# Phase tables in two buffers, lag matrices copied ahead of a unit's sums, and a second gated unit in other PSUM banks

### Which function is being tuned?

```python
for layer in range(DEPTH):                         # DEPTH = 2
    hn = rmsnorm(hs, mix_norm[layer])
    z = hn @ w_in[layer]
    u_s5, x_lru, g_lru = z[..., :512], z[..., 512:1024], z[..., 1024:1536]
    gates = sigmoid(z[..., 1536:] + merge_bias[layer])      # 2 x 1024
    y_a = s5_branch(u_s5, ...) @ s5_w_proj[layer]
    y_b = rglru_branch(x_lru, g_lru, ...) @ lru_w_proj[layer]
    hs = hs + (gates[..., 0, :] * y_a + gates[..., 1, :] * y_b) @ w_out[layer]
    hs = hs + channel_mixer(rmsnorm(hs, ffn_norm[layer]))   # dense, or experts

def s5_branch(u, ...):      # 32 groups of 16 inputs, 64 complex states each
    dt = exp(log_dt)
    a = exp((lam_re + 1j * lam_im) * dt)
    bb = (a - 1) / lam * b
    s = scan(s_t = a * s_{t-1} + bb @ u_t)
    y = gelu(real(c @ s) + d_skip * u)
    return y * sigmoid(y @ w_glu + b_glu)                   # the gated units
```

### Which lines change?

GpSimd's phase tables alternate between two buffers, the ladder starts as soon as the first turn exists and takes each further turn as it comes (`turn_ready` counts to 7), and only the copy into `decay` waits for the rotation of the batch before. `swapped` takes the place of `rot2`. ScalarE copies the lag matrices (`tapsT`) before it waits for the unit and evicts its sums. The second gated unit puts its sums into `side`. The last batch is transposed one product earlier and regrouped one product earlier, ScalarE copies `zt` before it applies the Gelu to the half that came through memory, and a warm-up of the Gelu table is left out. The rest of the diff keeps the counts.

```diff
-ACC_MIX, ACC_FF = 24, 16
+ACC_MIX, ACC_FF = 23, 16
+SIDE_MIX = 5
...
-        phase = place("phase", [P, 2, GB, NC], at=f)
+        phases = place("phases", [P, 2, 2, GB, NC], at=f)
...
-        swapped = place("swapped", [P, GB, NC], at=f)
+        swapped = rot2
...
+        def glu_sums(g, i):
+
+            return side[:, 2 * i:2 * i + 2, :] if g else acc[:, i, :, :]
...
-                    if done:
-                        pool.wait_ge(rot_ready, done)
-                    else:
+                    phase = phases[:, b % 2]
+                    if done > 1:
+                        pool.wait_ge(rot_ready, done - 1)
+                    if not done:
                         pool.wait_ge(turn_ready, 1)
                     pool.wait_ge(m1t_ready, done + 1)
-                    col1 = lambda x: x[:, gs].unsqueeze(2).to_broadcast([P, GB, NC - 1])
-                    link(g.tensor_copy(decay[:, :, 1:NC], col1(mag8)))
                     link(g.tensor_copy(phase[:, :, :, 1], turn[:, :, 0, gs]))
                     k = 1
                     for i in range(1, 7):
                         k *= 2
                         n = min(k, NC - k)
+                        if not done:
+                            pool.wait_ge(turn_ready, i + 1)
...
-                        if i < 6:
-                            link(last)
-                    last.then_inc(tab_ready, 1)
+                        link(last)
+                    if done:
+                        pool.wait_ge(rot_ready, done)
+                    col1 = lambda x: x[:, gs].unsqueeze(2).to_broadcast([P, GB, NC - 1])
+                    g.tensor_copy(decay[:, :, 1:NC], col1(mag8)).then_inc(tab_ready, 1)
...
             def s5_last(l, n):
 
-                a.activation(warm[:, :], ones[:, 0:1], ACT.Gelu_apprx_tanh)
                 act.wait_ge(p3_done, n + 1)
...
-                act.wait_ge(y_in, 16 * (l + 1) * MT)
-                a.activation(yt3[0:GS, :, :], yt3[0:GS, :, :], ACT.Gelu_apprx_tanh).then_inc(y1_ready, 1)
                 act.wait_ge(zt_done, l + 1)
...
+                act.wait_ge(y_in, 16 * (l + 1) * MT)
+                a.activation(yt3[0:GS, :, :], yt3[0:GS, :, :], ACT.Gelu_apprx_tanh).then_inc(y1_ready, 1)
...
+                    b, part = slot_of(k)
+                    if part == 0:
+                        n = l * NB + b
+                        act.wait_ge(taps_done, n + 1)
+                        a.activation(tapsT[:, PADW - P:PADW], side[0:GS, 2, TAPS:TAPS + P], ACT.Copy)\
+                            .then_inc(taps_ready, 1)
                     if l or k > 2:
                         arrived(u0 + k)
...
-                        act.wait_ge(taps_done, n + 1)
-                        a.activation(tapsT[:, PADW - P:PADW], side[0:GS, 2, TAPS:TAPS + P], ACT.Copy)\
-                            .then_inc(taps_ready, 1)
                         act.wait_ge(p1_done, n + 1)
...
-                        a.activation(live(l, gt[:, i, :]), summed(l, acc[:, i, :, :]), ACT.Sigmoid,
-                                     bias=col("b_glu", l, 2 * v + i)).then_inc(acc_free[i], 1)
+                        a.activation(live(l, gt[:, i, :]), summed(l, glu_sums(v, i)), ACT.Sigmoid,
+                                     bias=col("b_glu", l, 2 * v + i)).then_inc((side_free if v else acc_free)[i], 1)
...
+                v.nop().then_inc(turn_ready, 1)
                 for k in range(1, 7):
                     link_square(turn[:, 0, k, :], turn[:, 1, k, :], turn[:, 0, k - 1, :], turn[:, 1, k - 1, :])
-                v.nop().then_inc(turn_ready, 1)
+                    v.nop().then_inc(turn_ready, 1)
...
-                         between={2: lambda: turn_last(l), 5: lambda: regroup_last(l)} if k == U_IN - 1 else None)
+                         between={1: lambda: turn_last(l), 4: lambda: regroup_last(l)} if k == U_IN - 1 else None)
...
                 for g in range(U_GLU):
-                    free(0, a1 + g)
-                    free(1, a1 + g)
+                    if g == 0:
+                        free(0, a1)
+                        free(1, a1)
                     unit(u0 + U_IN + g, [(4 * i + k, i, y1h[:, k, :], y1l[:, k, :], k == 0, k == MT - 1)
                                          for k in range(MT) for i in range(2)],
-                         before={2 * k: (y1l_ready, l * MT + k + 1) for k in range(MT)} if g == 0 else None, short=l)
+                         before={2 * k: (y1l_ready, l * MT + k + 1) for k in range(MT)} if g == 0 else None, short=l,
+                         sums=[glu_sums(g, i) for i in range(2)])
```

More of the change, by code:

```diff
@@ L594, in _ @@
                         pool.dma_start(pbuf[:, b, :, :], s5m[l, b, :, :, :]).then_inc(pb_landed[b], 16)
-                link(g.memset(phase[:, 0, :, 0:1], 1.0))
-                link(g.memset(phase[:, 1, :, 0:1], 0.0))
+                link(g.memset(phases[:, :, 0, :, 0:1], 1.0))
+                link(g.memset(phases[:, :, 1, :, 0:1], 0.0))
                 link(g.memset(tapsT[:, 0:PADW - P], 0.0))
@@ L1326, in mixer @@
                         m = 2 * g + i
-                        dve.wait_ge(acc_free[i], a1 + g + 1)
+                        dve.wait_ge(*((side_free[i], l * SIDE_MIX + 1) if g else (acc_free[i], a1 + 1)))
                         if m >= 2:
@@ L1346, in mixer @@
                         dve.wait_ge(xl_ready, xh_at_mix(l) + m)
-                    freed, n = (side_free, l * DK // 2) if m % 2 else (acc_free, a0 + 16)
+                    freed, n = (side_free, l * SIDE_MIX + 1) if m % 2 else (acc_free, a0 + 15)
                     for i in range(2):
@@ L1869, in mixer @@
                         if m % 2 == 0:
-                            free(i, a0 + 16 + m // 2)
-                        elif l or m > 1:
-                            pe.wait_ge(side_free[i], l * DK // 2 + m // 2)
+                            free(i, a0 + 15 + m // 2)
+                        else:
+                            pe.wait_ge(side_free[i], l * SIDE_MIX + 1 + m // 2)
                     unit(u0 + U_IN + U_GLU + m,
@@ L1878, in mixer @@
                 for m in range(DK):
-                    free(m % 2, a0 + 20 + m // 2)
+                    free(m % 2, a0 + 19 + m // 2)
                     if m == 0:
```

### What does the profiler show before the change?

The page is one execution under the profiler, slowest core; times in us unless marked ns, Lnnn a source line. Parts: engine busy times, 40 slices in busy tenths (PEclk is TensorE's granted clock), DMA queues, the critical chain, the costliest instruction groups (busy, mean ns, idle before and its releaser), DMA issues. The chain is left out here.

```text
span 1781.3 us, 26935 instructions
## 1 busy us (share of the span) xinstructions
PE 1656.2 (93%) x10652; PEld 1474.0 (83%) x10652; DVE 1017.9 (57%) x1286; ACT 778.5 (44%) x949; POOL 361.5 (20%) x662
## 2 busy tenths in 40 slices
PE   5799989989999999998999989979999999999992
PEld 5798989989999999998887768757888777777872
DVE  7767375543332333324657656358656866965985
ACT  4254363233221222223353452237545755755772
POOL 7667550020000000004577620020000000000001
PEclk9899999999999999998999999989999999999996
DMA  4522222455223222224532222339856966976994
GB/s 158 115 80 79 77 66 84 144 183 207 83 95 95 84 88 89 95 84 138 123 92 77 76 74 83 108 119 414 306 195 237 376 225 233 384 260 221 366 368 159
DMA packets 99444, 291.24 MB, mean 163 GB/s; under 512 B 27376, under 2 KB 27504, under 8 KB 99200
## 3 DMA queue, kind: packets, MB, share of 16 engines
q1 hardware_dynamic: 84624, 245.43, 40.5%
q0 software_dynamic: 9504, 33.60, 5.3%
q10 hardware_dynamic: 5200, 10.64, 1.8%
HBM read 261.39 MB, written 28.24 MB: 163 GB/s over the span
## 5 line engine op out<-in xcount | busy, mean ns | idle before, releaser
L1728 PE MATMUL acc<-xh,wh 128*128 128x264 f32 (+1 forms) x1584 | 377.6, 308 | 6.1 <-DVEq L1364 2.2
L1144 DVE TENSOR_TENSOR mwl<-mraw,mwh 128x1024 fp32r<-128x1024 f32 x288 | 337.7, 1220 | 73.1 <-ACT mwh L1039 72.3
L1728 PE MATMUL acc<-xl,wh 128*128 128x264 f32 (+1 forms) x1584 | 369.7, 303 | 0.0
L1728 PE MATMUL acc<-xh,wl 128*128 128x264 f32 (+1 forms) x1584 | 368.7, 303 | 0.0
L1144 DVE TENSOR_TENSOR wl<-raw,wh 128x1024 fp32r<-128x1024 f32 x164 | 203.1, 1239 | 209.5 <-ACT wh L732 208.8
L1039 ACT ACTIVATE mwh<-mraw 128x1024 fp32r<-128x1024 f32 x288 | 288.3, 1053 | 62.2 <-PE acc L1993 32.9
L1728 PEld LDWEIGHTS acc<-xh,wh 128*128 128x128 f32 x1584 | 257.9, 191 | 21.3 <-issue 3.8
L1728 PEld LDWEIGHTS acc<-xh,wl 128*128 128x128 f32 x1584 | 256.0, 191 | 9.9
L1728 PEld LDWEIGHTS acc<-xl,wh 128*128 128x128 f32 x1584 | 256.3, 190 | 9.3
L732 ACT ACTIVATE wh<-raw 128x1024 fp32r<-128x1024 f32 x164 | 172.1, 1050 | 143.7 <-PE acc L1728 141.1
L1991 PE MATMUL acc<-mwh,xth 128*128 128x512 f32 x432 | 171.2, 396 | 8.0 <-ACT ytok L1105 5.4
(11 more groups left out here) (399 smaller groups left out, 2621.9 us busy)
## 6 DMA issues: line engine op xcount, KB each, us to landing
mraw<-in_W SPq DMA_DIRECT2D x288, 512.0 KB, 5.2
raw<-in_W SPq DMA_DIRECT2D x164, 512.0 KB, 3.5
xg_d<-zero POOLq DMA_DIRECT2D x15, 512.0 KB, 9.8
yg_d<-ytok POOLq DMA_DIRECT2D x9, 512.0 KB, 5.1
xt<-xg_d POOLq DMA_DIRECT2D x8, 512.0 KB, 8.3
pbuf<-in_s5m POOLq DMA_DIRECT2D x16, 192.0 KB, 3.2
yg_d<-zero POOLq DMA_DIRECT2D x5, 512.0 KB, 20.7
hs<-in_xT SPq DMA_DIRECT2D x8, 264.0 KB, 8.4
```

What stands on the lines that cost most here:

```text
L1144: return v.tensor_tensor(out, a, b, op)
L1728: ins = mm(out, w, x[:, t0:t1], start=first and i == 0, stop=last and i == 2)
```

### How long did it take before?

| | before |
|---|---|
| median of 3 runs | 1785.05 us |
| profiled execution | 1782.8 us, span 1781.3 us |
| PE busy | 1656.2 us (93%) |
| DVE busy | 1017.9 us (57%) |
| ACT busy | 778.5 us (44%) |
| POOL busy | 361.5 us (20%) |
| mean granted TensorE clock | 0.971 |

### What was predicted before the run?

TensorE was taken to bound the two mixers, its idle gaps being the winnable time. Gains of 9.4 + 7 + 4 + 3 = 23 us, less 8 us and 1 us added, net about 15 us: 1770 us, between 1757 and 1785.

### Faster or slower?

| | before | after |
|---|---|---|
| median | 1784.55 us (4 runs) | 1754.38 us (4 runs, 1752.58 to 1757.8) |
| profiled execution | 1782.8 us, span 1781.3 us | 1752.58 us, span 1751.1 us |
| PE busy, 10652 products | 1656.2 us | 1646.0 us |
| span less PE busy | 125.1 us | 105.1 us |
| mean granted TensorE clock | 0.971 | 0.979 |

(Busy, idle and clock are those of one execution each; in both kernels it took 1.8 us less than the median, and the granted clock of the changed kernel's other three was 0.976.)

What follows compares the result with a forecast made beforehand.

Steps and rivals of the forecast that it cites:

- the wait for the scan's state: TensorE in the mixers, 18.6 us in 6 waits: about 9.4 us of it was to go.
- the wait for the lag matrices: TensorE in the mixers, 8.6 us in 6 waits: copying before the eviction was to save about 7 us.
- the wait for the gated unit's sigmoid: TensorE in the mixers, 6.0 us in 4 waits: other banks for the second unit were to save about 4 us.
- The first wait: State wait in the first batch: its ladder, begun rung by rung, was to end some 3.5 us sooner.
- The other waits: The other four waits for the phase table, 5.9 us, were to go wholly.
- 8 us deducted for GpSimd and VectorE sharing the time: Ladder beside the previous batch's rotation: half a microsecond of new state wait for each of 16 batches, 8 us added.
- 3 us for the clock: TensorE's clock, which falls after idle gaps: 3 us allowed as gain from the shorter gaps.
- The earlier transposition of the last batch: Last batch in the mixers: its earlier transposition may wait 1 us, counted as added time.

### Why the forecast had the direction and half the size

The change made the kernel 30.2 us faster, 1784.55 to 1754.38 us, because TensorE, which everything in the two mixers waits for, lost 20.0 us of idle time and did the same products in 10.2 us less busy time, at a granted clock of 0.979 instead of 0.971. Three waits of TensorE became 23.6 us shorter; two that grew took back 4.7; the remaining 1.1 us of the idle time are smaller waits. The forecast was 1770 us with a lower bound of 1757: it took 23 us off for the three waits and the clock, and added 8 us that did not come.

- **The three waits were read rightly.** Forecast were 9.4 us off the wait for the scan's state, 7 off the wait for the lag matrices, 4 off the wait for the gated unit's sigmoid. The trace shows 9.4 (18.6 to 9.2), 8.2 (8.6 to 0.4) and 6.0 (all of it). The gated unit was undersized: 2 us were kept for a wait that would come back a little later, and the view of waits has none. The state wait came out right in part by luck. The first wait fell by 5.2 us instead of 3.5, but only because TensorE reached it 2.0 us later, having waited 3.2 us for `m3` just before; the state itself was ready 3.2 us earlier (72.36 instead of 75.60 us), close to the forecast. The other waits fell by 4.2 instead of 5.9, since four tables still came late there, by 2.4 us together.
- **The step that failed first: 8 us deducted for GpSimd and VectorE sharing the time.** The argument was that a ladder, the doublings by which GpSimd builds a batch's phase table, would no longer be held back by VectorE's rotation of the batch before (turning its states by the table, scanning them, turning them back), would run beside it and would stretch it into half a microsecond of new TensorE wait in each of 16 batches. (Only 14 have a next one in their layer.) The two do run together, for 2.3 to 2.8 us in eleven batches, but the ladder does not stretch the rotation. Rotations took 5.40 us on average after the change; with the ladder held back behind the rotation, and no overlap at all, they took 5.39, and the kernel was 10.0 us slower, not 8 us faster. What does stretch a rotation was there before the change: the products with which GpSimd builds `m1t` for the next batch. The pair of VectorE products that took 2.39 us, from which the deduction was drawn, ran beside two of these, and took 2.39 us beside them after the change as well.
- **The second step: 3 us for the clock; it was about 10.** TensorE's busy time for the same 10652 products went from 1656.2 to 1646.0 us. The longer waits were paid twice, once as idle time and once in the products after them. This is layer 1 of the kernel before, timeline of TensorE (start, us, idle before):

```profile
925.88 0.71 PE L1836 MATMUL side<-ident,tapsT 64*128 64x64 f32 x8 [2.00 <-ACT tapsT L899]
926.51 0.52 PE L1728 MATMUL acc<-xh,wh 128*128 128x512 f32 x1
926.85 0.61 PE L1728 MATMUL acc<-xl,wh 128*128 128x512 f32 x1
927.26 0.63 PE L1728 MATMUL acc<-xh,wl 128*128 128x512 f32 x1
...
929.82 0.60 PE L1728 MATMUL acc<-xh,wl 128*128 128x512 f32 x1
930.24 0.41 PE L1728 MATMUL acc<-xh,wh 128*128 128x512 f32 x1
930.49 0.40 PE L1728 MATMUL acc<-xl,wh 128*128 128x512 f32 x1
```

  After 2.00 us of idling the products start 0.43 us apart and, from 930.24 on, 0.24 us: eight or so products at nearly half pace, another 1.5 us. The stretches of that time show the granted clock (the third number from the end of a line):

```profile
927.26:929.82 2.56, 2.56 (x8) 1.97 (x6) 2.52 (x6) 0.91 (x1) 0.00 (x0) 0.50 0.26 107
930.20:934.00 3.80, 3.80 (x19) 3.09 (x18) 0.61 (x1) 0.06 (x1) 3.56 (x7) 0.99 0.58 190
```

  The same place in the kernel after has no wait and no slow product, and a granted clock of 1.00:

```profile
903.62 0.71 PE L1848 MATMUL side<-ident,tapsT 64*128 64x64 f32 x8
904.25 0.50 PE L1740 MATMUL acc<-xh,wh 128*128 128x512 f32 x1
904.59 0.40 PE L1740 MATMUL acc<-xl,wh 128*128 128x512 f32 x1
904.83 0.39 PE L1740 MATMUL acc<-xh,wl 128*128 128x512 f32 x1
```

  The two paces are those of the engine's two levels, 1.2 and 2.4 GHz. The Trainium skill, "TensorE: Matmul & The Clock Gate", section "What's actually happening", says that a gate sets the engine's clock by how busy it has been, to half rate or full and nothing between; the trace agrees: the granted clock is 0.50 and then 0.99, and 0.43 and 0.24 us differ by a factor of 1.8.

  Not every wait was paid twice. Of the six for the lag matrices in the kernel before, those of 1.74, 1.92 and 2.00 us have slow products behind them, those of 0.75, 0.95 and 1.24 us have none; the four for the gated unit's sigmoid, 1.40 to 1.58 us, have none either.
- **That waits alone do not explain the gain, runs showed.** With the tables put back TensorE idled 7.0 us more and was busy 6.0 us longer with the same products (11.5 us slower in the median); the state wait of the fifth batch of layer 0 was 3.4 us and the granted clock behind it 0.50, where the changed kernel waits 1.5 us and has 1.00. With the copy of the lag matrices put back it was 5.7 and only 1.9 us (7.5 us slower), and the slow products behind the 2.00 us wait were back. With the second gated unit put back it was 4.8 and 3.3 us (7.6 us slower), but behind its four waits the clock stayed at 1.00, so what the 3.3 us belong to is not shown. Executions of one kernel differ by 5 us and more, so a price of the clock per wait does not come out of these runs.
- **What was added was small and partly elsewhere.** The earlier transposition of the last batch was given 1 us and cost 1.5. Not foreseen was that the first batch's lag matrices, now early, meet a VectorE that still squares turns: 3.2 us of new wait. With the copy of the lag matrices put back alone this wait is not there; with the tables put back alone it is 2.6 us.
- **Where the tables' gain comes from.** Before the change GpSimd idled 32.0 us in 14 batches until a rotation was done before it began the next table, and 31.6 us in the run with the ladder held back; after it, none. This is from the view of the tile `state` in the kernel before, who waited for it (us, times):

```profile
  POOL decay L634: 32.0, 14
...
  PE side L1853: 18.6, 6
```

  Tables late for VectorE cost it 12.4 us before, 6.5 of them in the first batch, where the last turn was awaited, and 3.7 after; TensorE stood behind both. With the ladder held back alone it was 10.7 us, 1.3 of them in the first batch. The whole part is worth 11.5 us, and holding the ladder back alone takes 10.0 of it.

Left open are 3.6 us that none of the three parts put back accounts for by itself; what the reordering at the last batch is worth was not run. The first product behind it, that of the gated units, waits 0.7 us less in each layer than before.

### What carries over to other kernels?

Price a wait of the engine that everything waits for by what its own products do afterwards as well as by the gap: compare its busy time at equal instruction counts, before and after, and look at the granted clock behind each wait, since some are paid twice and some are not. Before deducting for two engines that will run side by side, look up in the timeline which instructions of the other engine stood beside the slow ones; here they were others than those that the change moved. A dependency that costs an off-path engine 2 us a batch matters in the batches where its result is what the others wait for, here 5 of 16.

### What did the runs show of the hardware?

VectorE's two 64-row products took 2.39 us together beside GpSimd's two products of 1.19 and 1.24 us, and some 0.42 us each elsewhere (median 424 ns, longest 1194). Each seems to have waited out one of GpSimd's instructions. The Trainium skill, "SBUF — State Buffer", section "SBUF: two separate sides", says that a VectorE instruction with two SBUF inputs and a GpSimd instruction that reads SBUF take the port pair that they share one at a time, for a whole instruction; these durations agree.

So it matters which GpSimd instructions stand beside. A rotation took 4.33 to 4.35 us in the last batch of each layer, where GpSimd did nothing, and 6.9 us where everything that GpSimd does for the next `m1t` fell into it: in the first batch and two others, before the change, after it, and in three of the four runs with a part put back or held back (with the copy of the lag matrices put back, those two took 6.6). Beside the first steps of a ladder, 0.20 to 0.48 us each in the second batch after the change, VectorE's products took 0.43 to 0.48 us.
